# Two modulation groups of the last layer summed on VectorE instead of multiplied on TensorE

**Profile.** One profiled execution on the slowest core, in us unless ns is written; L12 is line 12 of the kernel. 1 busy time (PEld: TensorE's weight loads), 2 busy tenths in 40 slices (PEclk: granted clock), 3 DMA queues, 4 the chain that ended last, 5 costly groups with the idle time before them and its releaser, 6 DMA issues.

```text
span 1714.6 us, 21638 instructions
## 1 busy us (share of the span) xinstructions
PE 1542.4 (90%) x8512; PEld 787.3 (46%) x8512; DVE 622.3 (36%) x1314; ACT 373.7 (22%) x766; POOL 212.7 (12%) x232
## 2 busy tenths in 40 slices
PE   5999999999999899999787887899999998888786
PEld 2434444555444454545344354445565544444343
DVE  2533447888733315322111111748522211111112
ACT  2311148888610100000000000228110000000000
POOL 2000002222210011011001002111001010101001
PEclk9999999999999999999999999999999999999999
DMA  9687658933489799999999999842599999999996
GB/s 373 246 321 287 258 217 222 319 123 135 147 274 288 253 380 425 425 425 426 427 426 428 427 427 419 326 183 70 224 364 425 419 424 427 425 426 426 427 427 268
DMA packets 145616, 572.67 MB, mean 334 GB/s; under 512 B 23963, under 2 KB 80811, under 8 KB 114688
## 3 DMA queue, kind: packets, MB, share of 16 engines
q1 hardware_dynamic: 124928, 525.24, 76.9%
q0 software_dynamic: 14560, 25.76, 4.2%
q10 hardware_dynamic: 6048, 20.58, 3.6%
HBM read 543.01 MB, written 49.25 MB: 345 GB/s over the span
## 4 chain that ended last, share of the span: by engine, by line
PE 57%; DMA 33%; DVE 6%; issue 2%; ACT 1%; POOL 0%; SPq 0%; ACTq 0%; DVEq 0%; POOLq 0%
DMA mem<-in_moe_w_down_dram 17%; DMA mem<-in_moe_w_up_dram 14%; PE bank L2066 12%; PE bank L638 9%; PE bank L2081 7%; PE bank L1007 6%; PE bank L952 4%; PE bank L2530 3%; PE bank L376 2%; PE bank L2640 2%; PE bank L974 1%; DMA mem<-in_ssd_w_in_dram 1%; PE bank L985 1%; DVE mem L1183 1%; PE bank L2052 1%
## 5 line engine op out<-in xcount | busy, mean ns | idle before, releaser
L2066 PE MATMUL bank<-mem 128*64 128x256 f32 x4096 | 495.3, 393 | 66.0 <-DMA mem<-in_moe_w_gate_dram 39.7
L2066 PEld LDWEIGHTS bank<-mem 128*64 128x64 f32 x4096 | 285.1, 135 | 273.7 <-DMA mem<-in_moe_w_gate_dram 62.6
L2081 PE MATMUL bank<-mem 128*64 128x512 f32 x1040 | 241.8, 608 | 45.4 <-DMA mem<-in_moe_w_down_dram 41.3
L638 PE MATMUL bank<-mem 128*128 128x512 f32 x384 | 171.2, 598 | 0.5 <-DMA mem<-in_ssd_w_in_dram 0.5
L2263 ACT ACTIVATE mem<-bank 128x256 f32<-128x256 f32 x65 | 25.0, 384 | 667.3 <-PE bank L2066 661.8
L2003 POOL DMA_INDIRECT ys_dram<-mem x61 | 61.2, 1003 | 746.4 <-DVE mem L2345 725.7
L2081 PEld LDWEIGHTS bank<-mem 128*64 128x64 f32 x1040 | 71.9, 139 | 176.0 <-issue 120.9
L2345 DVE TENSOR_TENSOR mem<-bank,mem 128x512 f32<-128x512 f32 x65 | 45.0, 692 | 227.7 <-PE bank L2081 173.2
L2324 DVE TENSOR_TENSOR mem<-mem,bank 128x256 f32<-128x256 f32 x65 | 27.4, 422 | 260.3 <-PE bank L2066 150.8
L952 PE MATMUL bank<-mem 128*128 128x512 f32 x256 | 115.9, 595 | 0.0
L638 PEld LDWEIGHTS bank<-mem 128*128 128x128 f32 x384 | 70.8, 190 | 97.2 <-issue 94.9
(11 more groups left out here) (356 smaller groups left out, 1509.2 us busy)
## 6 DMA issues: line engine op xcount, KB each, us to landing
mem<-in_moe_w_up_dram SPq DMA_DIRECT2D x61, 2048.0 KB, 25.3
mem<-in_moe_w_gate_dram SPq DMA_DIRECT2D x61, 2048.0 KB, 24.4
mem<-in_moe_w_down_dram SPq DMA_DIRECT2D x60, 2048.0 KB, 26.2
mem<-in_mod_w_dram SPq DMA_DIRECT2D x24, 2048.0 KB, 8.2
ys_dram<-consts SPq DMA_DIRECT2D x55, 512.0 KB, 7.6
mem<-in_ssd_w_in_dram SPq DMA_DIRECT2D x10, 2048.0 KB, 9.5
mem<-ac_dram ACTq DMA_DIRECT2D x32, 512.0 KB, 4.2
mem<-in_ssd_w_out_dram SPq DMA_DIRECT2D x4, 2048.0 KB, 9.4
```

Source lines behind the costliest of these rows:

```text
L638: mm = nc.tensor.matmul(psum[c % 2][:, :], lhsT=w[:, k, (c % 4) * P:(c % 4 + 1) * P], rhs=aT[0][:, k, :], start=(k == 0), stop=(k == KD - 1))
L2066: mm = nc.tensor.matmul(bank[half * BR:(half + 1) * BR, 0:HF], lhsT=x[:, k], rhs=w[k][:, half::2], start=(k == 0), stop=(k == KD - 1), ski ...
L2081: mm = nc.tensor.matmul(bank[half * BR:(half + 1) * BR, :], lhsT=ht[:, k // 2, k % 2 * BR:(k % 2 + 1) * BR], rhs=w[:, k, half * COLS:(half ...
```

**Old kernel.**

- median of 3 runs: 1718.55 us
- the profiled execution's own time: 1716.39 us
- its span: 1714.6 us
- PE busy in the span: 1542.4 us (90%)
- DVE / ACT / POOL busy: 622.3 / 373.7 / 212.7 us
- HBM read and written over the span: 345 GB/s

**Task.**

```
for layer in range(DEPTH):                                   # DEPTH = 2, D = 1024
    mod_l = split((silu(c)     @ mod_w[layer] + mod_b[layer]), 6)   # for the latent tokens
    mod_c = split((silu(c_ctx) @ mod_w[layer] + mod_b[layer]), 6)   # for the context tokens
    sh1, sc1, g1, sh2, sc2, g2 = mod_l
    csh1, csc1, cg1, csh2, csc2, cg2 = mod_c
    a_l = modulate(x_lat, norm1_g[layer], sh1, sc1)
    a_c = modulate(x_ctx, norm1_g[layer], csh1, csc1)
    m_l, m_c = mixer(a_l, a_c, ...)      # layer 0: Mamba-2 SSD mixer; layer 1: attention
    x_lat = x_lat + g1 * m_l
    f_l = modulate(x_lat, norm2_g[layer], sh2, sc2)
    if last: x_lat = x_lat + g2 * hier_moe(f_l)
    else:    x_ctx = x_ctx + cg1 * m_c;  ...; both streams get their hier_moe part
```

**Modification.** Twelve modulation units belong to the last layer. The change takes two of its three groups, the ones with g1, sh2 and with sc2, g2, from PE to DVE: DVE multiplies each slice k of mod_w (128 partitions, 2048 columns) by the latent conditioning vector's number of each partition and adds the eight slices up in a 128 x 2048 accumulator, in halves of 1024 columns; then PE sums that accumulator over the partitions with four matmuls against ones. So the eight units of these two groups have no matmuls of their own. They are spread (`mod_at`) over chunks 3, 5, 7, 9, 11, 13, 15 and 17, all in the middle ring place. The loads' places and their order of places are the same; which unit a load brings and what its successor waits for are not. Chunk 13 and chunk 20 take the partition sums; DVE adds the bias of these groups after chunks 14 and 21. The group of sh1 and sc1 is moved behind the first summed one. POOL's and DVE's waits for `mod_dram` are for all six groups now. A semaphore (`dt_w`) is merged into another (`dt_x`) with the same events counted one further.

```
+        MOD_COLS_OF = [0, 1, 2, 4, 3, 5]
+        MOD_SUMS = (3, 5)
+        mod_at = [4, 5, 6, 12, 7, 13, 8, 14, 9, 15, 10, 20, 11, 21, 16, 22, 17, 23, 18, 19]
+        SUM_AT = {13: 3, 20: 5}
...
-            early += [("xbc", u)] + [("mod", q) for q in range(at, min(at + 4, 2 * MODU))]
+            early += [("xbc", u)] + [("mod", q) for q in mod_at[4 * u:4 * u + 4]]
...
-                return (mod_mm, m + 1) if kind == "mod" else (cv_mm, 4 * (m + 1))
+                if kind == "xbc":
+                    return cv_mm, 4 * (m + 1)
+                return (mod_sum, mod_summed(m)) if m // 4 in MOD_SUMS else (mod_mm, mod_done(m))
...
+        def mod_sum_dve(dve, q):
+            g, u = divmod(q, 4)
+            n = U_EARLY["mod", q]
+            unit_wait(dve, n)
+            w = unit(n, k=2)
+            if u:
+                dve.wait_ge(mod_sum, mod_summed(q) - 1)
+            for kk in range(2):
+                k = 2 * u + kk
+                for half in range(2):
+                    cs = slice(half * 1024, (half + 1) * 1024)
+                    acc = mod_acc[g][:, cs]
+                    if k == 0:
+                        ins = nc.vector.tensor_scalar(acc, w[:, kk, cs], silu_c[:, k, 0:1], None, ALU.mult)
+                    else:
+                        ins = nc.vector.scalar_tensor_tensor(acc, w[:, kk, cs], silu_c[:, k, 0:1], acc, ALU.mult, ALU.add)
+                    if kk + half < 2:
+                        link(dve, ins)
+            ins.then_inc(mod_sum, 1)
+
+        def mod_sum_pe(pe, g):
+            pe.wait_ge(mod_sum, mod_summed(4 * g + 3))
+            pe.wait_ge(mod_ev, g - 1)
+            for j in range(4):
+                mm = nc.tensor.matmul(psum[mod_bank(g)][32 * j:32 * j + 2, :], lhsT=consts[:, C_ONE:C_ONE + 2],
+                                      rhs=mod_acc[g][:, j * COLS:(j + 1) * COLS], start=True, stop=True,
+                                      skip_group_check=True)
+            mm.then_inc(mod_mm, 1)
...
         def mod_after(c):
-            return range(MOD_FIRST + c, min(MOD_FIRST + c + 1, 2 * MODU))
+            return [q for q in mod_at[c:c + 1] if q // 4 not in MOD_SUMS]
+
+        def mod_sum_after(c):
+            return [q for q in mod_at[c:c + 1] if q // 4 in MOD_SUMS]
...
@@ conv_pe, at the end of chunk c
+                if c in SUM_AT:
+                    mod_sum_pe(pe, SUM_AT[c])
                 mod_pe(pe, mod_after(c))
...
@@ conv_dve, behind the five taps of chunk c
                 st.then_inc(cv_out, 1)
+                if c - 1 in SUM_AT:
+                    mod_dve(dve, [4 * SUM_AT[c - 1] + 3])
                 mod_dve(dve, mod_after(c))
+                for q in mod_sum_after(c):
+                    mod_sum_dve(dve, q)
```

More of the change, by code:

```diff
@@ L145, in hybrid_block @@
             mine, other = (0, 2) if u % 2 == 0 else (2, 0)
-            at = MOD_FIRST + 4 * u
-            early += [("xbc", u)] + [("mod", q) for q in range(at, min(at + 4, 2 * MODU))]
+            early += [("xbc", u)] + [("mod", q) for q in mod_at[4 * u:4 * u + 4]]
             early_slots += [mine, other, 1, other, 1]
@@ L189, in hybrid_block @@
         mod_mm = sem("mod_mm")
+        mod_sum = sem("mod_sum")
         cv_mm = sem("cv_mm")
@@ L219, in used, with mod_summed, mod_done @@
             return (moe_gate, moe_up, moe_down)[which], MB[l] + last_block(l, w) + 1
+        def mod_summed(q):
+            return sum(g < q // 4 for g in MOD_SUMS) * 4 + q % 4 + 1
+        def mod_done(q):
+            sums = sum(g < q // 4 for g in MOD_SUMS)
+            return q + 1 - 3 * sums if q // 4 not in MOD_SUMS else 4 * (q // 4 - sums) + sums + 1
         def last_block(l, w):
@@ L265, in unit_source @@
                 if kind == "mod":
-                    l, r = divmod(m, MODU)
-                    c, k = r // 4 * MODC, m % 4 * 2
+                    l, c = divmod(MOD_COLS_OF[m // 4], MODG)
+                    c, k = c * MODC, m % 4 * 2
                     return a["mod_w"][l, :, c:c + MODC].rearrange("(p k) n -> p k n", k=KD)[:, k:k + 2, :]
@@ L379, in mod_pe @@
                 mm.then_inc(mod_mm, 1)
+        mod_acc = {3: region(A_BCT, MODC), 5: region(A_BCT + 2048, MODC)}
+        def mod_sum_dve(dve, q):
[25 more added lines that the diff above has]
+            mm.then_inc(mod_mm, 1)
         def mod_clear_dve(dve):
@@ L389, in mod_dve @@
                 if u == 3:
-                    dve.wait_ge(mod_mm, q + 1)
+                    dve.wait_ge(mod_mm, mod_done(q))
                     dve.wait_ge(mod_b_in[g % 2], 32 * (g // 2 + 1))
@@ L397, in mod_bias_pool @@
         def mod_bias_pool(pool, g):
-            l, c = divmod(g, MODG)
+            l, c = divmod(MOD_COLS_OF[g], MODG)
             for r in range(2):
@@ L443, in norm1_pool @@
             if l:
-                mod_wait(pool, MODG + 1)
+                mod_wait(pool, NG)
                 for s in range(2):
@@ L728, in hybrid_block @@
         dt_u = sem("dt_u")
-        dt_w = sem("dt_w")
         dt_l = sem("dt_l")
@@ L766, in dt_dve @@
             link(dve, nc.vector.tensor_scalar(w, u, 1.0, None, ALU.add))
-            nc.vector.tensor_scalar(m, w, 1.0, None, ALU.is_equal).then_inc(dt_w, 1)
-            dve.wait_ge(dt_w, 1)
+            nc.vector.tensor_scalar(m, w, 1.0, None, ALU.is_equal).then_inc(dt_x, 1)
+            dve.wait_ge(dt_x, 2)
             dve.wait_ge(dt_l, 1)
@@ L779, in dt_dve @@
                                     bc(nega.rearrange("p (d h) -> p d h", d=2), 1, NT), ALU.mult).then_inc(dt_A, 1)
-            nc.vector.tensor_scalar(lndt, dtf, DT_TINY, None, ALU.max).then_inc(dt_w, 1)
+            nc.vector.tensor_scalar(lndt, dtf, DT_TINY, None, ALU.max).then_inc(dt_x, 1)
         def decay_dve(dve):
@@ L803, in dt_act @@
             nc.scalar.activation(u, w, ACT.Exp, scale=-1.0).then_inc(dt_u, 1)
-            act.wait_ge(dt_w, 1)
+            act.wait_ge(dt_x, 2)
             nc.scalar.activation(lg, w, ACT.Ln).then_inc(dt_l, 1)
@@ L812, in decay_act @@
                                      ACT.Exp).then_inc(ex_ev, 1)
-            act.wait_ge(dt_w, 2)
+            act.wait_ge(dt_x, 3)
             nc.scalar.activation(lndt, lndt, ACT.Ln).then_inc(dt_l, 1)
@@ L1358, in norm2_pool @@
                 pool.wait_ge(at_q, 4)
-            mod_wait(pool, NG if l else MODG)
+            mod_wait(pool, NG)
             pool.dma_start(wrt[l][:, :, 0:EG], a["moe_w_group"][l].rearrange("(k p) n -> p k n", p=P)).then_inc(n2_in, 16)
```

**Estimate beforehand.** PE was taken to bound the stage. Four longer blocks +8.5, chunk 4 earlier -1.93, second partition sum +1.0 gave +7.6; clock +6.8 made +14.4: 1730.8 us profiled, 1733 median, range 1723 to 1741.

**After the run.** Run time went up by 0.82%.

The changed kernel takes 1731.71 us (median of 4 runs, 1730.88 to 1732.32) against 1718.09 us of the kernel before beside it (4 runs, 1716.01 to 1718.77): a ratio of 1.0082, with a 95% interval of 1.0068 to 1.0096. It is slower by 13.6 us; 14.4 were forecast. The profiled execution took 1730.88 us, its span 1729.0 us; the profiled execution of the kernel before took 1716.39 us, so the two traces differ by 14.5 us.

A forecast was written before the change was run, and what follows sets the result against it.

The forecast's parts named there:

- PE alone would gain 13.4 us: On PE, eight units gone save 15.4 us, two partition sums cost 2.0; gain 13.4 us if everything else kept up.
- A sum of 5.24 us that ends 16.7 us after its chunk began: On DVE, a unit's four instructions take 5.24 us behind the taps, freeing the middle place at chunk 5's start + 16.7.
- The nearest row: On DVE, the same multiply-and-add form elsewhere takes 1284 ns; used to size the sum.
- The xbc lands 13.0 us after its issue, bounds 11.6 to 14.6: The w_in load ahead of chunk 8 waits for 2 MB in front and lands 13.0 us after issue.
- the pair at 231 us: Two w_in units issued back to back, landing after 9.8 and 14.6 us; 512 KB of ACT's read taken as 1.1 us.
- each load had the DMA engines for itself there: Before the change, the middle-place and xbc loads went out 9.5 us apart, each having the DMA engines for itself.
- Waits of 6.1, 6.1, 6.1 and 4.2 us: PE stands still ahead of chunks 8, 12, 16 and 20 for these times, waiting for the xbc.
- its blocks: Four blocks, starting at chunks 4, 8, 12 and 16, take 158.4 us instead of 149.9, +8.5.
- 1.7 us of clock per gap, bounds 0 and 3.4: PE's clock drops after each of four waits, costing 1.7 us per gap, +6.8 us in all.
- the row at 37 to 40 us: Trace stretch behind light work and waits, where PE's clock ran at 0.50 for a loss of 1.5 us.
- Costed at nothing: Merged semaphore, last group's later evacuation (POOL about 16 us later, 26.04 us of cover), store and later stages add nothing.
- The rival with an xbc that is not held up: At block ends, the xbc lands about 8.8 us after chunk 7 began; blocks 35.0 us, total 1709 us; 6 in 100.

The follow-up runs named there:

- experiment 1: Changed kernel with the xbc load issued ahead of the middle place's load at chunks 8, 12 and 16: 1721.6 us, ratio 1.0016.
- Kernel 2: Changed kernel with each DVE sum except chunk 3's put ahead of its chunk's taps instead of behind them: 1709.9 us, ratio 0.9949.
- experiment 4: Changed kernel with 7, 5, 4 and 3 useless matmuls filling PE's waits ahead of chunks 8, 12, 16 and 20: 1723.7 us, ratio 1.0039.
- Kernel 5: Kernel 2 with ACT's two 512 KB reads of ac_dram issued at chunk 9 instead of 7: 1708.9 us, ratio 0.9952.
- Experiment 6: Changed kernel with ACT's two reads of ac_dram issued at chunk 9 instead of 7, nothing else: 1729.0 us, ratio 1.0059.

**Why the prediction was right.**

Sign, size and mechanism held: a load that waits for DVE stands ahead of the xbc, PE waits, and the clock falls (experiments 1, 2 and 4 take away the one or the other). The sizes of single terms did not all hold.

- *PE alone would gain 13.4 us.* The 7.4 us chunks came as forecast (95.82 from 88.42), and the partition sum's row has 1.04 us. Kernel 5 shows this gain: its trace begins the scan at 249.63 instead of 259.67 us, 10.0 earlier, with 3.4 us of waits left.
- *A sum of 5.24 us that ends 16.7 us after its chunk began.* Measured 5.24 us, ending at 88.42 + 16.6. The nearest row had the very form: 1284 ns there, 1284 ns here.
- *The xbc lands 13.0 us after its issue, bounds 11.6 to 14.6.* Measured from issue to chunk start: 14.3, 12.4, 11.9 and 12.5 us. All lie within the bounds, but the middle is partly luck: three were 0.5 to 1.2 shorter, and chunk 8's was 1.3 longer. What the working left out is ACT's 1 MB at chunk 7. Experiment 6 puts it at 1.75 us of wait. Such traffic (7.6 us to landing for 512 KB) was used to correct the pair at 231 us and not looked for at chunk 7. So the working is also wrong where it says that each load had the DMA engines for itself there: in the kernel before the same two reads went out at 107.1 and 107.5 us, 2 us ahead of the xbc. No cost of theirs shows in it, as the next xbc took the same 9.5 us without them; they cost something in the changed kernel, where a second 2 MB load was under way.
- *Waits of 6.1, 6.1, 6.1 and 4.2 us.* Measured 7.10, 5.25, 4.41 and 3.46: 20.2 instead of 22.5 us. Of these 22.5 the prediction had itself put 1.0 into the first partition sum (chunk 13), which leaves 21.5, so its blocks were 1.3 us too long and not 2.3.
- *1.7 us of clock per gap, bounds 0 and 3.4.* The four chunks lost 2.79, 2.49, 1.70 and 1.70 us, 8.7 instead of 6.8; experiment 4 got 8.0 of them back. The long gaps cost more than the row at 37 to 40 us that was taken. The Trainium skill, "TensorE: Matmul & The Clock Gate", section "Loop structure matters more than you think", shows a long DMA wait ahead of a matmul, and says that the matmul then runs cold, at 4/8. The trace agrees at each of these four waits, of 3.46 to 7.10 us.
- *Costed at nothing.* The scan did not suffer: POOL's products stood ready 9.4 us ahead of its next wait, where 26.04 less 16 was forecast, and the only wait for the stored modulation is 1.1 us of DVE's, against 1.9 us before.

The rival with an xbc that is not held up, 1709 us, was given 6 in 100. It is what the kernel comes to once the middle place is freed earlier and ACT's reads are out of the way: in kernel 5 (1708.9 us) the four blocks last 140.5 us where it said 140.0. Kernel 2 meets its number too (1709.9 us), but its four blocks last 146.0 us; there the match is in part luck.

Two errors in sizes, waits too long by 1.3 us and clock too cheap by 1.9 us, went against each other. Up to the scan the change cost 15.3 us, 0.9 more than forecast, and 0.8 us came back later for a cause that is not known. That the total of the profiled executions came within 0.1 us of the forecast is luck, then; the mechanism is not.

**What to carry to other kernels.**

Moving work to an idle engine also moves the moment at which its input buffer comes free. Where loads go through one ordered queue, work out for each buffer when it is released now, and what stands behind the load that waits for it; an idle engine that is idle *before* its dependent work should do the new work there and not behind it. If PE has to wait some us in any case, price the slow matmuls after the wait too.

**What the runs showed of the hardware that was not expected.**

Whether a gap drops the clock is not a matter of its length alone. All gaps on PE ahead of a chunk's 16 records, which last 7.13 us at full clock, from the timelines of this study:

| gap, us | chunk behind it, us |
|---|---|
| 0.23 to 1.82 (15 gaps) | 7.13 |
| 3.19 | 8.83 |
| 3.30 and 3.40 | 7.13 and 7.13 |
| 3.46 and 3.51 | 8.83 and 8.83 |
| 4.41 and 4.36 | 8.83 and 8.83 |
| 4.74 | 9.70 |
| 5.25, 5.29, 5.35 | 9.62, 9.20, 9.14 |
| 6.49 and 7.10 | 10.06 and 9.92 |

Up to 1.8 us none dropped it here, from 3.46 us on all did, and between lies either. Three gaps of 2.35 to 2.42 us ahead of modulation units (experiment 1) left it up. Yet in the scan of the kernel before, a gap of 1.87 us that ended at 329.6 us was followed by a drop: the clock was full up to there and 0.50 from 331 to 335 us. What sets these cases apart is not shown; no run varies what the engine did before a gap of one length.
